# A hybrid encoder step on eight cores: eight PSUM banks and four joined units at the start of the up projection, scores one unit later, first weights in another queue

### Which function is being tuned?

```python
def hybrid_layer(x, ...):
    xn = rmsnorm(x, norm1_g)
    proj = xn @ w_in
    b_a, c_a, x_a, qkv, z, beta_raw, a_raw, gate_a, gate_b = jnp.split(proj, _in_offsets(), axis=-1)
    u, new_buf_a = causal_conv(c_a * x_a, buf_a, conv_a_w)
    y_a = (b_a * u) @ w_a_out
    ...                                   # short convolution, SiLU, normed q and k, beta, g
    o, S_new = gated_delta_rule(q, k, v, beta, g, S0, chunk)
    o = rmsnorm(o, onorm_g) * jax.nn.silu(z)
    y_b = o.reshape(Bn, L, W_VV) @ w_b_out
    mixed = jax.nn.sigmoid(gate_a) * y_a + jax.nn.sigmoid(gate_b) * y_b
    h = x + mixed @ w_o
    f = jnp.square(jax.nn.relu(rmsnorm(h, norm2_g) @ w_up)) @ w_down
    return h + f, new_buf_a, new_buf_qkv, S_new
```

### What does the change do?

Four things change. The `up` units take their PSUM banks in turn from eight (0, 1, 2, 4, 5, 6, 7, 3) instead of four. The first four of them, instead of three, are begun together, each with the tiles 0 to 4 instead of 0 to 5; then tile 5 is done for all four, then 6, then 7, where before each unit was ended by itself. The pair of decay and score steps comes one unit later in the order, both times. In the front the first quarter of the first weights is loaded by SyncE's queue, second in it, instead of ScalarE's, and three warm-up matmuls are made instead of four.

```diff
-OP_AFTER = (19, 21)
-N_WARM = 4
+OP_AFTER = (20, 22)
+N_WARM = 3
@@
-EARLY = {"wo": (2, 6), "up": (3, 6)}
+EARLY = {"wo": (2, 6), "up": (4, 5)}
@@
 MIX_JOB = JOBS.index(("wo", 0))
+UP_JOB = JOBS.index(("up", 0))
+UP_BANKS = (0, 1, 2, 4, 5, 6, 7, 3)
@@
-    bank_of = lambda job: job % 2 if N_FOUR <= job < MIX_JOB else job % 4
+    bank_of = lambda job: (job % 2 if N_FOUR <= job < MIX_JOB else
+                           UP_BANKS[(job - UP_JOB) % 8] if UP_JOB <= job < UP_JOB + TF else job % 4)
@@
             sp.dma_start(x_raw[:, 0, 0:X_CUT], x_t[:, 0, 0:X_CUT]).then_inc(x_first, 16)
+            sp.dma_start(kvw[:, 0, 0:KV_CUT], w_kv[0, :, 0:KV_CUT]).then_inc(kv_first, 16)
             sp.dma_start(x_raw[:, 0, X_CUT:NX], x_t[:, 0, X_CUT:NX]).then_inc(x_in[0], 16)
@@
                     split_products(n, kind, i, part, bank, 0, early)
                     if i == together - 1:
-                        for m in range(n - i, n + 1):
-                            split_products(m, kind, UNITS[m][1], 0, bank_of(UNITS[m][3]), early, KD).then_inc(unit_done, 1)
+                        for k in range(early, KD):
+                            for m in range(n - i, n + 1):
+                                done = split_products(m, kind, UNITS[m][1], 0, bank_of(UNITS[m][3]), k, k + 1)
+                                if k == KD - 1:
+                                    done.then_inc(unit_done, 1)
@@
                     pe.wait_ge(h_folded, 3)
+                    pe.wait_ge(*released[max(m for m in range(job_of["dn", 0]) if bank_of(m) == 4)])
                     mm(ps[:, 4, 0:OWN], ones, hsq[:, 0, :], start=True, stop=True).then_inc(mlp_ssq, 1)
@@
                 nc.scalar.dma_start(vec[:, :], vectors).then_inc(con_in, 16)
-                nc.scalar.dma_start(kvw[:, 0, 0:KV_CUT], w_kv[0, :, 0:KV_CUT]).then_inc(kv_first, 16)
                 nc.scalar.dma_start(w8[:, :, :], w_gate).then_inc(w8_in, 16)
```

### What did one profiled run look like?

The page is one execution under the profiler, slowest core; times in us unless marked ns, Lnnn a source line. Parts: engine busy times, 40 slices in busy tenths (PEclk is TensorE's granted clock), DMA queues, the critical chain, the costliest instruction groups (busy, mean ns, idle before and its releaser), DMA issues.

```text
span 465.9 us, 10611 instructions; the slowest of 8 cores (459.4 to 465.9 us)
## 1 busy us (share of the span) xinstructions
PE 435.3 (93%) x3515; PEld 415.8 (89%) x3515; DVE 313.1 (67%) x593; ACT 223.7 (48%) x518; POOL 155.4 (33%) x193
## 2 busy tenths in 40 slices
PE   5999999999999997999999998998989999989985
PEld 2998999999999996998888878998979999989985
DVE  1794876799867786354553558685887777856762
ACT  3870424477674421433435162365656766554641
POOL 1001010212211568750000001043788776446361
PEclk9898999999999999899999999997999999998998
DMA  7911011110323985343212455676756777767741
GB/s 201 317 63 47 0 46 46 46 46 2 137 82 103 288 268 191 137 152 122 91 48 93 173 195 179 185 260 195 227 192 220 269 254 239 224 212 224 250 137 51
DMA packets 22064, 72.35 MB, mean 155 GB/s; under 512 B 2936, under 2 KB 4476, under 8 KB 22012
## 3 DMA queue, kind: packets, MB, share of 16 engines
q1 hardware_dynamic: 21292, 70.84, 46.2%
q10 hardware_dynamic: 720, 0.85, 0.7%
HBM read 70.51 MB, written 1.17 MB: 154 GB/s over the span
## 4 chain that ended last, share of the span: by engine, by line
PE 48%; DVE 20%; issue 9%; DMA 8%; ACT 6%; POOL 5%; DVEq 1%; ACTq 1%; POOLq 0%; SPq 0%
PE ps L653 19%; PE ps L976 7%; DMA w_ring<-w_units 6%; POOL hidden L1944 4%; DVE hidden_sq L1753 4%; DVE w_lo L1672 3%; DVE inv_part L1563 3%; DVE inv_rows L1565 2%; DMA kv_raw<-w_kv 2%; ACT w_hi L1274 2%; PE ps L874 2%; PE ps L859 2%; PE ps L886 2%; PE ps L996 2%; PE ps L776 2%
## 5 line engine op out<-in xcount | busy, mean ns | idle before, releaser
L1274 ACT CAST w_hi<-w_ring 128x1024 fp32r<-128x1024 f32 x67 | 69.9, 1047 | 16.2 <-DMA w_ring<-w_units 14.6
L1672 DVE TENSOR_TENSOR w_lo<-w_ring,w_hi 128x1024 fp32r<-128x1024 f32 x45 | 62.3, 1389 | 19.8 <-ACT w_hi L1274 19.8
L1898 POOL TENSOR_TENSOR w_lo<-w_ring,w_hi 128x1024 fp32r<-128x1024 f32 x22 | 53.2, 2419 | 66.1 <-ACT w_hi L1274 58.6
L996 PE MATMUL ps<-h_scaled,w_hi 128*128 128x288 f32 x256 | 67.0, 348 | 5.6 <-DVE up_sum L1749 4.0
L976 PE MATMUL ps<-xn,w_ring 128*128 128x144 f32 (+1 forms) x512 | 68.8, 292 | 3.2 <-DVE o_pt L1639 2.8
L996 PE MATMUL ps<-hidden,w_hi 128*128 128x288 f32 x256 | 65.2, 346 | 4.8 <-DVE w_lo L1672 3.1
L976 PEld LDWEIGHTS ps<-xn,w_ring 128*128 128x128 f32 x512 | 65.5, 193 | 4.1 <-issue 3.7
L653 PE MATMUL ps<-x_hi,kv_hi 128*128 128x348 f32 (+1 forms) x192 | 64.2, 334 | 3.8 <-DVE x_lo L1392 3.8
L653 PE MATMUL ps<-x_hi,kv_lo 128*128 128x348 f32 (+1 forms) x192 | 62.9, 328 | 0.0
L653 PE MATMUL ps<-x_lo,kv_hi 128*128 128x348 f32 (+1 forms) x192 | 62.8, 327 | 0.0
L997 PE MATMUL ps<-hidden,w_lo 128*128 128x144 f32 x256 | 58.5, 234 | 0.0
(11 more groups left out here) (283 smaller groups left out, 798.7 us busy)
## 6 DMA issues: line engine op xcount, KB each, us to landing
w_ring<-w_units SPq DMA_DIRECT2D x107, 512.0 KB, 4.5
x_raw<-x_t SPq DMA_DIRECT2D x7, 520.0 KB, 13.4
kv_raw<-w_kv SPq DMA_DIRECT2D x7, 512.0 KB, 3.4
w_over_a<-w_units SPq DMA_DIRECT2D x4, 512.0 KB, 5.3
kv_raw<-w_units SPq DMA_DIRECT2D x2, 512.0 KB, 4.0
x_res<-x_t SPq DMA_DIRECT2D x1, 576.0 KB, 4.8
w_over_hi<-w_units SPq DMA_DIRECT2D x1, 512.0 KB, 4.3
w_over_lo<-w_units SPq DMA_DIRECT2D x1, 512.0 KB, 5.8
```

Of the source, the lines that this page charges most:

```text
L996: whole = lambda: mm(ps[:, bank, 0:2 * OWN], hi[:, w], x, start=first, stop=last)
L1274: nc.scalar.copy(sw_hi[m % NSPLIT][:, :], slot_of(n)).then_inc(hi_act, 1)
L1672: tensor(sw_lo[m][:, :], slot_of(n), sw_hi[m][:, :].bitcast(F32), ALU.subtract).then_inc(lo_dve, 1)
L1898: tensor(sw_lo[m][:, :], slot_of(n), sw_hi[m][:, :].bitcast(F32), ALU.subtract).then_inc(lo_pool, 1)
```

### How long did it take before?

| what | value |
|---|---|
| time, median of 3 runs | 470.09 us (469.48 to 494.76) |
| the profiled execution's own time | 467.43 us |
| its span, slowest core (core 2) | 465.9 us, granted TensorE clock 0.974 |
| spans of the eight cores | 459.4 to 465.9 us |
| TensorE matmul busy | 435.3 us (93%) |
| VectorE, ScalarE, GpSimd busy | 313.1, 223.7, 155.4 us |
| chain that ended last, by engine | PE 48%, VectorE 20%, issue 9%, DMA 8%, ScalarE 6%, GpSimd 5% |

### Did it help?

Slower: a run takes 0.55% more time than it did.

| | median | runs |
|---|---|---|
| kernel before | 469.50 us | 20 |
| changed kernel | 471.14 us | 20 |

The ratio is 1.0055 with a 95% interval of 1.0039 to 1.0071. So the changed kernel was slower by about half a per cent, where 464.7 us were forecast. Its profile is of an execution of 475.62 us, the slowest of the 20.

The account below looks back on a forecast made before the run. TensorE was taken to bound the recurrence, the helpers' loop the up stage, and weight loads the down stage. Gains of 2.8 + 0.7 + 1.7 + 0.2 = 5.4 us off 470.1 gave 464.7 us, range 460.5 to 468.5.

Parts of the forecast that it names:

- 0.7 us behind the wait for the scores: Recurrence, behind the o_pt gap: clock 0.82 over 8 us, at most 1.4 us lost; half counted as gain, 0.7 us.
- Scores one unit later: Recurrence: a whole unit between the scores and TensorE's wait for o_pt removes nearly all of it, 2.8 us.
- Eight banks: Up stage: removes seven waits for up_sum, 4.0 us, but TensorE does not hold the stage, so nothing counted.
- Start of the up stage: Four units with five tiles each fill TensorE's 1.6 us wait for the sixth h_scaled tile; 1.7 us gained.
- the first units then end about when ScalarE comes free: Start of the up stage: first units end about when ScalarE is free for lo_part, shrinking its 2.2 us wait.
- The 2.2 us wait that I priced: Start of the up stage: ScalarE's only wait for TensorE there, expected to shrink.
- strongest way to be slower: Four units end together and later, helpers start late at a falling clock, longer queue delays x, score gain lost: about 473 us.
- Front: Start of the kernel: the 3.2 us wait for the first x_lo shortens, next x tiles as late as before; 0.2 us gained.

### Why was the prediction wrong?

**The main cause of the measured slowdown is the clock.** In the changed kernel's profile TensorE was granted 0.81 in two dense stretches, most of 147 to 185 us and 6 to 15 us from 300 us on, on all eight cores, and the mean clock of 0.960 to 0.967 in all 20 runs shows that it was not one execution alone. Stage by stage, the projection units and the recurrence took 132.7 us there and 128.3 us when the same program ran later without such stretches, the `wo` units 17.0 instead of 15.8 us, and the median core's span was 466.6 instead of 462.7 us. With the clock at 1.00 in those stretches the changed kernel took 465.59 us against 468.01 us of the kernel before (0.9973, 0.9946 to 1.0000), and on another chip 467.84 against 468.93 us (0.9990, 0.9958 to 1.0022): a little faster or the same, not slower. No part of the change run alone had a stretch at 0.81 either.

The prediction's sum had no term for this. It let the clock only rise, by 0.7 us behind the wait for the scores, and left the dense stages at the clock of the profile before. In its place stood 3.9 us more on the median core. As an estimate, these 3.9 us less the 1.3 us that the change gained at the clock of 1.00 make 2.6 us slower, and the ratio of 1.0055 is 2.6 us.

The Trainium skill, "TensorE: Matmul & The Clock Gate", section "Part 1: The HAM clock gate", tells of a peak-current limit that takes a whole die to 13/16 of the clock once three of its cores run dense matmuls, and holds it there while the load lasts. 13/16 is 0.8125, and the 0.81 in these traces agrees. The rest does not: the longest stretch was 27.6 us on cores 0 and 1 and 16.4 us on cores 2 and 3 of the same die, and in later runs the same program on eight cores had 1.00 from 150 to 180 us.

**What stays open:** whether the change helped bring the low clock on. It does not do so by itself, as the later runs on two chips show. But in that one comparison the clock seems to have met the two kernels unequally: the kernel before took 469.50 us there against 468.0 to 468.9 us in the later sessions, 0.6 to 1.5 us more, and the changed kernel 471.14 us against 465.6 and 467.8 us, 3.3 to 5.5 us more. The clock of those 20 runs of the kernel before is not known; its one profile, without a stretch at 0.81, is of another execution. Within an execution the waits that the change takes away end at 184 us and later, behind the first fall to 0.81 at 146 to 148 us; of the change only the front lies ahead of it.

**The clock apart, the prediction was still too high.** It forecast a gain of 5.4 us; with the clock at 1.00 in those stretches the change was worth 1.3 us (0 to 2.5) on one chip and 0.5 us (from 2.0 us faster to 1.0 us slower) on another, by the ratios. The 465.59 us lie near the 464.7 us forecast only because the kernel before took 468.01 us in that session and not 470.1. The terms of the forecast:

- *Scores one unit later, forecast 2.8 us for TensorE's wait for o_pt and 0.7 us for the low clock behind it; measured 1.8 us (0.7 to 2.9) with the scores moved alone.* The mechanism was right: a whole unit between the scores and the unit that wants their bank takes the wait for o_pt away on all cores. The size was taken from the slowest core of one profile. On the eight cores of another run the wait was 0.5 to 2.7 us, 1.9 us on average. And the second pair of scores now takes the bank of a projection unit that VectorE has not read yet, a new wait (for u_pre) of 0.5 us on most cores and 1.4 us on one. The clock behind the scores still fell to 0.50 on three of eight cores, so the 0.7 us for it can have come in part at most.
- *Eight banks, forecast nothing; right.* The wait for up_sum fell from 4.0 us to none, and 4.5 us for GpSimd's w_lo and 2.7 us for VectorE's stand in its place in the up stage. From the first lo_part, ScalarE's copy at the end of the first `up` unit, to the last up_sum ScalarE, VectorE and GpSimd need 70.8 us with the up part alone or without it. TensorE ended the `up` units 8.4 us before the last up_sum instead of 6.5 us (by the medians of the cores in the two profiles of the first comparison), and then waited for hidden in the down stage.
- *Start of the up stage, forecast 1.7 us less, from four units begun together in the gap where TensorE waits for h_scaled; measured 1.7 us more in the time with the up part alone (ratio 1.0036, 1.0007 to 1.0065).* The first lo_part came after 8.7 us on nearly all cores, where the old start took 7.3 to 10.3 us with medians of 7.9 to 8.8 us in four profiles. The step that failed: "the first units then end about when ScalarE comes free". With four units ended tile by tile the first one is complete after 29 of 32 tiles, before after 20 of 24, and ScalarE then waited for it on all eight cores, 0.4 to 1.6 us. (Behind the slower `wo` units of the first comparison the start took 7.4 to 8.6 us.) The 2.2 us wait that I priced stood on the slowest core, whose clock had fallen to 0.50; in a second run of the kernel before it stood on two of eight cores only, with 0.8 and 1.1 us. I had also not seen that the second and third unit need the banks of late `wo` units: two waits for h, 0.9 us together, had been hidden behind the wait for h_scaled. The prediction had named a later common end of the four units as its strongest way to be slower, with a clock that still falls; the later end came, in small, and the clock did not fall there.
- *Front, the first weights in SyncE's queue and three warm-up matmuls, forecast 0.2 us less; measured 0.4 us more to the end of the key/value products, and 1.4 us more in the time (ratio 1.0030, 1.0008 to 1.0052) with the front alone.* I took it that the next x tiles come as late as before. They come later: with the 128 KB of weights ahead of it in the queue the rest of the first x tile held ScalarE up for 2.39 us on one core, where in the old order nothing waited for it, and the second tile's x_lo began at 13.00 instead of 12.63 us. A rival is not excluded: with three warm-up matmuls the clock from 5 to 25 us averaged 0.81 instead of 0.90, and no run has the one without the other. And the whole change with its front put back took 466.74 us, with it 465.59 us, each against 468.01 us: there the loss did not show.

How the 1.7 us of the up part and the 1.4 us of the front divide between the stage times (up to 0.8, and 0.4 us, at the median core) and the spread of the cores, of which the slowest sets the time, is not settled.

### What carries over to other kernels?

Price a wait by all cores, not by the slowest core of one profile: that core was chosen for its bad luck, and a wait there can be missing on its neighbours. When a gap is filled by joining units, count when the *first* of them is complete, since that is what the engines behind it wait for, and list the waits that the old gap was hiding. Before a difference of half a per cent is explained, compare the granted clock of all runs of both kernels, and not of one profile each.

### What did the runs show of the hardware that was not expected?

- A granted clock of 0.81 on all eight cores, first at 145.9 to 148.1 us of each core's own time, in stretches of 6 to 28 us, with a low mean clock in all 20 runs of one session; in later runs of the same program on two chips there was none. TensorE had been busy without a gap for 27 us and more before it fell; equally dense stretches elsewhere kept 1.00 (120 to 147 us in the same profile, 27.00 us busy of 27).
- A wait that is taken away does not always take the clock's fall with it: with the scores moved and the gap of up to 2.8 us gone, the clock still fell to 0.50 for 3.4 us at about 192 us on three of eight cores, behind the new, shorter wait for u_pre, while the core with the longest such wait (1.4 us) kept 1.00; with the old order it fell at 184 to 192 us on four cores in one run and six in another. With the whole change it was six in each of two later runs.
- One warm-up matmul fewer, with the first weights in the other queue, went with a lower clock in the front: 0.81 to 0.84 from 5 to 25 us in three profiles, against 0.89 to 0.93 in five with the old front.
